# Two modulations' matrix products move from a SwiGLU stage into the attention stage, which is rearranged

### What is the reference?

```python
def ada_params(c, w, b):
    mod = jax.nn.silu(c) @ w + b
    shift, scale, gate = jnp.split(mod, 3, axis=-1)
    return shift[:, None, :], scale[:, None, :], gate[:, None, :]

def modulated_residual(x, c, g, w_mod, b_mod, fn):
    shift, scale, gate = ada_params(c, w_mod, b_mod)
    h = rms_norm(x, g) * (1 + scale) + shift
    return x + gate * fn(h)

def dilated_attention_mixer(h, positions, w_qkv, w_o):
    ...
    qkv = (h @ w_qkv).reshape(b, s, 3, nh, HEAD_DIM)
    q = rope(qkv[:, :, 0], positions).reshape(b, s, N_GROUPS, HEADS_PER_GROUP, HEAD_DIM)
    k = rope(qkv[:, :, 1], positions).reshape(b, s, N_GROUPS, HEADS_PER_GROUP, HEAD_DIM)
    v = qkv[:, :, 2].reshape(b, s, N_GROUPS, HEADS_PER_GROUP, HEAD_DIM)
    outs, lses = [], []
    for g, (window, dil) in enumerate(ATTN_GROUPS):
        o, l = dilated_group_attention(q[:, :, g], k[:, :, g], v[:, :, g], dil, window // dil)
        outs.append(o)
        lses.append(l)
    alpha = jax.nn.softmax(jnp.stack(lses, axis=2), axis=2)
    o = jnp.stack(outs, axis=2) * alpha[..., None].astype(h.dtype)
    return o.reshape(b, s, ATTN_WIDTH) @ w_o

def swiglu(h, w_gate, w_up, w_down):
    return (jax.nn.silu(h @ w_gate) * (h @ w_up)) @ w_down
```

### What was edited?

- The units of `fourth` and `fifth` (36) leave the SwiGLU and stand behind the attention's 12 in the stream of weights. TensorE takes them up in between: 12 in the rotation, 12 among the scores, 6 ahead of the first transposes, 6 among the values. They have a semaphore of their own. Their last steps (copy, turn, bias) move into the output projection.
- The masked double copies of the queries are gone: the scores of two heads are products with 64-row operands in the two halves of the array's rows, two heads in turn. The values of two heads are products in the two halves of its columns, also in turn.
- The mask of the attention is loaded in the block of the rotation, into another place.
- Scores are kept negated, so that the minimum is the exponential's bias and its negation is left out.
- Four buffers for transposed probabilities in place of two; outputs are copied in the block of the values, two tiles as soon as four heads are done.

```diff
-    def __init__(self, k, groups, c, width, bank):
+    def __init__(self, k, groups, c, width, bank, done=None):
         self.k, self.groups, self.c, self.width, self.bank = k, groups, c, width, bank
+        self.done = done or k.mm
         self.units = groups * KD // 4
-        self.at = 7 if width == 1 else width * (groups - 1)
+        self.at = 7 if width == 1 else 22
         part = self.at + 32
...
                            start=v == 0, stop=v == self.units - 1, skip_group_check=True)
-        mm.then_inc(k.mm.sem, 1)
+        mm.then_inc(self.done.sem, 1)
...
         self.units = sum(m.units for m in each)
+        self.done = each[0].done if each else None
...
             v -= m.units
+class Filling:
+    def __init__(self, k, ada, place):
+        self.k, self.ada, self.place, self.given = k, ada, place, 0
+        self.done, self.base = ada.done, ada.done.base
+        self.done.base += ada.units
+    def some(self, pe, n):
+        for v in range(self.given, min(self.given + n, self.ada.units)):
+            self.ada.unit(pe, self.place + v, v)
+            self.given += 1
+    def refill(self, sp, first=0, n=None):
+        k = self.k
+        for v in range(first, self.ada.units if n is None else first + n):
+            u = self.place + v
+            sp.wait_ge(self.done.sem, self.base + v + 1)
+            sp.dma_start(k.ring[:, k.slot(u), :], k.a["weights"][k.unit + u + RING]).then_inc(k.w_in[k.slot(u)], 16)
+    def wait(self, eng, n=None):
+        eng.wait_ge(self.done.sem, self.base + (self.ada.units if n is None else n))
...
-def stage_out_residual(k, x, gate, rms, finish=None):
+def stage_out_residual(k, x, gate, rms, finishes):
...
             def before(o):
-                if o == 1 and finish:
-                    finish.tensor(pe)
+                if o % 2 and o // 2 < len(finishes):
+                    finishes[o // 2].tensor(pe)
                 if o >= 4:
...
         def _(dve):
-            if finish:
-                finish.vector(dve)
             for o in range(8):
+                if o % 2 == 0 and o // 2 < len(finishes):
+                    finishes[o // 2].vector(dve)
                 dve.wait_ge(k.mm.sem, k.mm.at(out_done[o]))
...
         def _(act):
-            if finish:
+            for finish in finishes:
                 finish.scalar(act)
...
     seven = Seven(k, p, k.H[:, :, LAT], S, 7680, done)
-    ends = [sum(m.units for m in ada.each[:n + 1]) - 1 for n in range(3)]
-    turn = {next(u for u in range(KF) if p.at(u) > p.place[1, ends[n]]): n for n in range(2)}
     with nc.Block() as block:
...
                     ada.unit(pe, place, v)
-                if u in turn:
-                    finishes[turn[u]].tensor(pe)
...
                 if o == 7:
-                    finishes[2].tensor(pe)
+                    finish.tensor(pe)
             gemm(k, pe, 8, KF, lambda kk: A[:, kk, :], lambda o: k.ps[:, o % 4, 0:S],
...
                     second_half(u - 1)
-                if u in turn:
-                    act.wait_ge(k.mm.sem, k.mm.at(unit_done[p.place[1, ends[turn[u]]]]))
-                    finishes[turn[u]].scalar(act)
                 seven.product_done(act, u, seven.P2)
...
-def stage_attention(k, pre):
+def stage_attention(k, pre, ada):
...
     W = k.W
-    q2 = W[:, 0:16 * S].rearrange("p (o t) -> p o t", o=16)
+    q = W[:, 0:8 * S].rearrange("p (o t) -> p o t", o=8)
     kT = W[:, 16 * S:24 * S].rearrange("p (o t) -> p o t", o=8)
...
+    mask = k.H[:, 0:6, LAT]
     owner = [t // KD for t in range(16 * KD)] + [16 + u for u in range(4) for _ in range(UT)]
...
     k.unit += 12
+    fill = Filling(k, ada, 0)
     with nc.Block() as block:
+        @block.sync
+        def _(sp):
+            sp.dma_start(mask, k.a["attn_mask"]).then_inc(k.dma.sem, 16)
+            fill.refill(sp, 0, 12)
+            sp.wait_ge(k.dma.sem, k.dma.at(16))
         @block.tensor
...
                 pe.matmul(k.ps[:, o % 4, 0:S], lhsT=k.prot, rhs=raw[:, o, :], start=True, stop=True).then_inc(k.mm.sem, 1)
+                if o % 4 != 3:
+                    fill.some(pe, 1)
...
                 dve.wait_ge(k.dve.sem, k.dve.at(o + 1))
-                if o < 8:
-                    link(dve.tensor_tensor(tmp, tmp, rot, ALU.add))
-                    for h in range(2):
-                        link(dve.tensor_scalar(q2[:, 2 * o + h, :], tmp, k.v("hmask", h), None, ALU.mult))
-                else:
-                    link(dve.tensor_tensor(kT[:, o - 8, :], tmp, rot, ALU.add))
+                link(dve.tensor_tensor(q[:, o, :] if o < 8 else kT[:, o - 8, :], tmp, rot, ALU.add))
             link.close()
+    k.dma.base += 16
     k.dve.base += 16
...
-    mask = k.H[:, 0:6, CTX]
-    mx = k.sm[:, 0:30]
     sums = k.sm[:, 32:62]
...
     nmx = k.sm[:, 128:158]
+    pt = lambda h: k.H[:, 2 * (h % 4):2 * (h % 4) + 2, CTX]
     with nc.Block() as block:
...
         def _(sp):
-            sp.dma_start(mask, k.a["attn_mask"]).then_inc(k.dma.sem, 16)
-            sp.wait_ge(k.dma.sem, k.dma.at(16))
+            fill.refill(sp, 12, 12)
...
         def _(pe):
-            for h in range(NHEAD):
-                if h >= 4:
-                    pe.wait_ge(k.dve.sem, k.dve.at(h - 3))
+            for o in range(8):
+                heads = range(2 * o, min(2 * o + 2, NHEAD))
+                if o >= 2:
+                    pe.wait_ge(k.dve.sem, k.dve.at(heads[-1] - 3))
                 for b in range(2):
-                    mm = pe.matmul(k.ps[:, h % 4, b * S:(b + 1) * S], lhsT=q2[:, h, b * P:(b + 1) * P],
-                                   rhs=kT[:, h // 2, :], start=True, stop=True)
-                mm.then_inc(k.mm.sem, 1)
+                    for h in heads:
+                        rows = slice(64 * (h % 2), 64 * (h % 2) + 64)
+                        mm = pe.matmul(k.ps[:, h % 4, b * S:(b + 1) * S], lhsT=q[rows, o, b * P:(b + 1) * P],
+                                       rhs=kT[rows, o, :], start=True, stop=True)
+                        if b:
+                            mm.then_inc(k.mm.sem, 1)
+                if 0 < o < 7:
+                    fill.some(pe, 2)
...
         def _(dve):
-            link = Link(k.dvel, dve)
-            dve.wait_ge(k.dma.sem, k.dma.at(16))
             for h in range(NHEAD):
...
                 dve.wait_ge(k.mm.sem, k.mm.at(h + 1))
-                dve.scalar_tensor_tensor(Pm[:, h, :, :], k.ps[:, h % 4, :].rearrange("p (b s) -> p b s", b=2), 0.125,
-                                         mask[:, 2 * g:2 * g + 2, :], ALU.mult, ALU.add).then_inc(k.dve.sem, 1)
+                dve.scalar_tensor_tensor(Pm[:, h, :, :], k.ps[:, h % 4, :].rearrange("p (b s) -> p b s", b=2), -0.125,
+                                         mask[:, 2 * g:2 * g + 2, :], ALU.mult, ALU.subtract).then_inc(k.dve.sem, 1)
                 dve.wait_ge(k.dve.sem, k.dve.at(h + 1))
-                link(dve.tensor_reduce(mx[:, 2 * h:2 * h + 2], Pm[:, h, :, :], axis=AX.X, op=ALU.max))
-                dve.tensor_scalar(nmx[:, 2 * h:2 * h + 2], mx[:, 2 * h:2 * h + 2], -1.0, None, ALU.mult).then_inc(k.pool.sem, 1)
-            link.close()
+                dve.tensor_reduce(nmx[:, 2 * h:2 * h + 2], Pm[:, h, :, :], axis=AX.X, op=ALU.min).then_inc(k.pool.sem, 1)
...
                 for b in range(2):
-                    act.activation(Pm[:, h, b, :], Pm[:, h, b, :], ACT.Exp, bias=nmx[:, 2 * h + b:2 * h + b + 1],
+                    act.activation(Pm[:, h, b, :], Pm[:, h, b, :], ACT.Exp, bias=nmx[:, 2 * h + b:2 * h + b + 1], scale=-1.0,
                                    accum_out=sums[:, 2 * h + b:2 * h + b + 1]).then_inc(k.act.sem, 1)
...
             act.activation(lse, sums, ACT.Ln)
-    k.dma.base += 16
     k.mm.base += NHEAD
...
     with nc.Block() as block:
+        @block.sync
+        def _(sp):
+            fill.refill(sp, 24)
         @block.vector
...
             part = lambda t, g: t[:, 10 * g:10 * g + 10]
-            link(dve.tensor_tensor(lse, lse, mx, ALU.add))
+            link(dve.tensor_tensor(lse, lse, nmx, ALU.subtract))
             link(dve.tensor_tensor(top, part(lse, 0), part(lse, 1), ALU.max))
...
             link.close()
+            dve.memset(k.H[64:128, 7, LAT], 0.0)
+            for j in range(4):
+                dve.wait_ge(k.pel.sem, k.pel.at(min(4 * j + 4, NHEAD)))
+                for o in (2 * j, 2 * j + 1):
+                    r = P if o < 7 else 64
+                    dve.tensor_copy(k.H[0:r, o, LAT], k.ps[0:r, 2 + j, (o % 2) * S:(o % 2) * S + S])
...
                 act.wait_ge(k.mm.sem, k.mm.at(h + 1))
-                if h >= 2:
-                    act.wait_ge(k.pel.sem, k.pel.at(h - 1))
-                act.activation(k.H[:, 0:2, CTX] if h % 2 == 0 else k.H[:, 2:4, CTX],
+                if h >= 4:
+                    act.wait_ge(k.pel.sem, k.pel.at(h - 3))
+                act.activation(pt(h),
                                k.ps[:, h % 2, :].rearrange("p (b s) -> p b s", b=2), ACT.Copy).then_inc(k.act.sem, 1)
...
```

(72 more changed lines are left out.)

### What did one profiled run look like?

One profiled execution on the slowest core, in us unless ns is written; L12 is line 12 of the kernel. 1 busy time (PEld: TensorE's weight loads), 2 busy tenths in 40 slices (PEclk: granted clock), 3 DMA queues, 4 the chain that ended last, 5 costly groups with the idle time before them and its releaser, 6 DMA issues. The chain is left out here.

```text
span 3396.2 us, 55035 instructions
## 1 busy us (share of the span) xinstructions
PE 3149.0 (93%) x24450; PEld 1936.3 (57%) x24450; DVE 1034.7 (30%) x2279; ACT 590.4 (17%) x1334; POOL 225.4 (7%) x198
## 2 busy tenths in 40 slices
PE   7999996899999999899988999999898888888998
PEld 5888784633333333354765544444644777777887
DVE  4355015311000110032163333410313555551560
ACT  1010012200000000041243200000202443432100
POOL 0000000000000000000121100000001222130000
PEclk8999997899999999989989899999798999898999
DMA  9778841179998899811002133333211000004340
GB/s 376 301 277 344 323 161 58 56 295 385 382 374 351 349 390 393 355 38 62 2 1 112 50 149 124 124 118 142 73 39 52 14 25 14 14 3 187 124 149 13
DMA packets 88495, 577.08 MB, mean 170 GB/s; under 512 B 9536, under 2 KB 15936, under 8 KB 20672
## 3 DMA queue, kind: packets, MB, share of 16 engines
q1 hardware_dynamic: 84800, 568.27, 42.9%
q10 hardware_dynamic: 3456, 5.24, 0.4%
HBM read 567.19 MB, written 6.29 MB: 169 GB/s over the span
## 5 line engine op out<-in xcount | busy, mean ns | idle before, releaser
L267 PE MATMUL ps<-H,ring 128*128 128x256 f32 (+1 forms) x2480 | 807.9, 489 | 15.6 <-ACT H L557 8.9
L267 PEld LDWEIGHTS ps<-H,ring 128*128 128x128 f32 x2480 | 481.1, 195 | 339.8 <-issue 300.1
L267 PE MATMUL ps<-W,ring 128*128 128x256 f32 (+1 forms) x1616 | 498.4, 470 | 12.1 <-DVE W L2916 8.0
L1765 PE MATMUL ps<-ring,W 128*32 128x512 f32 (+1 forms) x2816 | 461.4, 594 | 1.7 <-ACT H L1824 1.7
L267 PEld LDWEIGHTS ps<-W,ring 128*128 128x128 f32 x1616 | 308.8, 192 | 204.1 <-issue 174.1
L1765 PEld LDWEIGHTS ps<-ring,W 128*32 128x32 f32 (+1 forms) x2816 | 142.5, 123 | 306.6 <-issue 304.0
L1788 PE MATMUL ps<-ring,W 128*64 128x512 f32 (+1 forms) x1408 | 231.1, 594 | 0.0
L2046 DVE SCALAR_TENSOR_TENSOR W<-ps,vec,W 128x189 f32<-128x189 f32 (+3 forms) x396 | 173.2, 437 | 14.0
L1788 PEld LDWEIGHTS ps<-ring,W 128*64 128x64 f32 (+1 forms) x1408 | 70.9, 123 | 156.9 <-issue 156.9
L3441 POOL TENSOR_TENSOR ring<-ring 128x512 f32<-128x512 f32 x96 | 124.6, 1314 | 527.7 <-DVE ring L3465 460.0
L1873 DVE TENSOR_TENSOR H<-ps,H 128x256 f32<-128x256 f32 x66 | 28.0, 424 | 303.2 <-ACT H L1815 303.2
(11 more groups left out here) (429 smaller groups left out, 3220.3 us busy)
## 6 DMA issues: line engine op xcount, KB each, us to landing
ring<-weights SPq DMA_DIRECT2D x528, 1024.0 KB, 7.7
rkv<-W ACTq DMA_DIRECT2D x16, 256.0 KB, 2.0
ring<-rkv SPq DMA_DIRECT2D x8, 512.0 KB, 3.6
X<-tokens SPq DMA_DIRECT2D x2, 1024.0 KB, 8.8
ring<-rw_tiles SPq DMA_DIRECT2D x8, 256.0 KB, 2.7
rkv<-W ACTq DMA_DIRECT2D x8, 128.0 KB, 2.5
ring<-rkv SPq DMA_DIRECT2D x8, 128.0 KB, 3.6
out<-X SPq DMA_DIRECT2D x8, 128.0 KB, 1.9
```

Source lines behind the costliest of these rows:

```text
L267: mm = pe.matmul(out(o), lhsT=k.ring[:, k.slot(at), p * P:(p + 1) * P], rhs=rhs(kk), start=kk == 0, stop=kk == kt - 1)
L1765: mm = pe.matmul(ps[at:at + n, r, :], lhsT=moe.Hg[:, kt, FIRST * e + first:FIRST * e + first + n], rhs=w[e][:, kk * WIDE:(kk + 1) * WIDE], ...
```

### How fast was the old version?

| stretch of the trace (us) | what runs | TensorE busy | VectorE busy | ScalarE busy | granted clock | DMA share | GB/s |
|---|---|---|---|---|---|---|---|
| 235.0 to 472.0 | SwiGLU, most of it | 233.79 | 68.84 | 23.98 | 0.99 | 0.77 | 298 |
| 472.0 to 528.5 | queries, keys, values | 56.50 | 0.00 | 5.25 | 1.00 | 0.41 | 149 |
| 528.5 to 558.5 | rotation | 15.86 | 24.53 | 2.60 | 0.63 | 0.10 | 35 |
| 558.5 to 588.5 | scores | 18.71 | 21.81 | 18.11 | 0.84 | 0.08 | 27 |
| 588.5 to 623.5 | combination, values, copies | 25.88 | 13.58 | 11.55 | 0.84 | 0.00 | 1 |
| 623.5 to 660.0 | output projection | 33.38 | 6.24 | 6.42 | 0.87 | 0.35 | 130 |

### Faster or slower?

Faster: a run takes 1.6% less time than it did.

The changed kernel took 3343.3 us (median of 4 runs, 3342.2 to 3345.7) beside 3397.8 us before (3394.5 to 3398.6): 54.5 us less, ratio 0.9842 with a 95% interval of 0.9825 to 0.9859. The forecast was 3352 us with a range of 3340 to 3367.

What follows compares the result with a forecast made beforehand. TensorE was taken to bound the SwiGLU, but not the attention, where VectorE holds rotation, scores and softmax. 3398.5 - 33 (SwiGLU) - 15.5 (attention) + 2 (back) = 3352 us, 8 times in 10 between 3340 and 3367.

Steps and rivals of the forecast that it cites:

- The SwiGLU, forecast 33 us less: SwiGLU, TensorE-bound: 36 of 48 modulation units leave, 18 pairs at 1.85 us each, 33 us less.
- VectorE's sums end soon enough not to replace them: SwiGLU: vector sums for the next block don't become the limit once the pairs leave, though with little to spare.
- The rotation, forecast 6 us less: Attention's rotation: removing the head-mask products, 5.6 us busy with 0.6 idle, saves 6 us.
- Scores to transposes, forecast 7 us less and about 2 back: Attention's scores and softmax: mask wait 4.5 us and negations 2.5 us less; about 2 us come back.
- these six might run a little late for the transfers: Ahead of the transposes: 25 units must stream in 67 us, so the six fills there may run a little late.
- The halves should roughly pay for the fills among scores and values: Attention's scores and values: paired array halves save roughly what the modulation units placed there cost.
- Values and copies were forecast 2.5 us shorter: Attention's values: most of the output copies' block, 2.4 us busy in seven of eight copies, goes: 2.5 us.
- Two modulation ends cost 1 us, a warm TensorE saves as much: Output projection: two modulation ends cost another 1 us, about what a TensorE kept warm there saves.
- The slower end, transfers one after another at 7.7 us each: Attention: 25 units don't stream and need 193 us, 113 us more, about 3462 us; chance of slower 0.03.

### Why the time fell by 54.5 us, and where the prediction was right or off

**The main cause.** The gain has two halves of about equal size. With the units moved and the rest of the attention as before except for the early load of the mask, the kernel took 3367.8 us, 29.6 us less (ratio 0.9914, 0.9897 to 0.9930). With the attention rearranged, the mask loaded early as well and the units left in the SwiGLU, it took 3368.0 us, 29.5 us less (0.9913, 0.9893 to 0.9933). Together they gave 54.5 us. The single largest term is the work of TensorE taken out of the SwiGLU: its stretch with queries, keys and values went from 358.9 to 321.5 us. The attention could take those 36 units because TensorE had been busy for only 60.0 of its 94.5 us and the DMA engines had moved only 20 GB/s. It is now busy for 72.7 of 81.3 us and they move 408:

```profile
528.50:623.00 94.50, 60.01 (x214) 33.55 (x212) 59.92 (x162) 32.27 (x84) 0.00 (x0) 0.78 0.06 20
```

```profile
490.30:571.60 81.30, 72.67 (x502) 29.61 (x501) 52.41 (x131) 31.53 (x85) 0.00 (x0) 0.94 0.99 408
```

(the attention behind queries, keys and values, before and after: length, then PE, PEld, DVE, ACT and POOL busy, granted clock, DMA share, GB/s).

**The SwiGLU, forecast 33 us less: right in mechanism, too small in size.** The forecast took the 1.85 us that a pair of units occupies, times 18. The measured price of a pair is the difference of two block periods, 8.30 us with it and 6.26 us without, 2.04 us: 18 pairs make 36.7 us, and two of the modulations' last steps on TensorE (0.81 us each, 242.11 to 242.92 in the timeline before) left with them. That makes 38.3 us; measured were 37.4 us. The missed 0.2 us of a pair lie in the change between full-width products and those of 32 columns, 0.1 us on each side. The Trainium skill, in "TensorEngine Tiling (Array Packing)", section "Key Properties", says that changing the tiling mode drains TensorE; the trace agrees, with that 0.1 us as its size here.

**"VectorE's sums end soon enough not to replace them": right.** Without a pair in the block, the last sum ends at 219.14 us and the product that waits for it starts at 219.29:

```profile
218.45 0.69 DVE L998 TENSOR_TENSOR W<-ring,W 128x512 f32<-128x512 f32 x1
```

The margin is 0.15 us, so taking still more TensorE work out of such a block would soon gain nothing; no run tried that.

**The rotation, forecast 6 us less: right, but for the units.** It went from 28.7 to 23.3 us, 5.4 us less, with 12 units inside. Without units it took 22.5 us, so 12 units cost it 0.8 us.

**Scores to transposes, forecast 7 us less and about 2 back: 2.0 us measured.** The block of the scores became 5.8 us shorter (31.33 to 25.58 us from its first product to the first step of the combination); without units it was 6.4 us shorter, close to the 7 of the forecast. The six units ahead of the transposes gave 3.8 back. Two things were misjudged. First, the 12.8 us that TensorE was idle there were taken as room for six units, but they lie on both sides of a block's end. The units wait for the end, and only 4 us remain from there to where the transposes could begin. Second, they run after an idle time of 4.4 us and at a mean clock of 0.67, between the levels of 1.2 and 2.4 GHz, and take 7.8 us; three pairs at full clock, 1.85 us each, would take 5.6. The forecast also said that these six might run a little late for the transfers. In the changed kernel TensorE did not wait for a transfer there. It did when three of the six were placed before the block's end: units came every 2.5 us, and from the rotation to the projection the trace was only 0.8 us shorter.

**"The halves should roughly pay for the fills among scores and values": right for the scores, too low for the values.** The halves are those of the array, in which the products of two heads now run side by side. Values and copies were forecast 2.5 us shorter and were 5.9 us shorter, 29.2 to 23.3 us, with six units among them. Without units they took 18.3 us. The eight instructions of two heads take 1.02 us where four of one head took 1.01, so each of seven pairs saves 1.0 us, and the copies behind the values are gone but for the last, so that TensorE idles 1.1 us ahead of the projection and not 3.7. The six units cost 5.0 us. The Trainium skill, in "TensorEngine Tiling (Array Packing)", section "Key Properties", says that different tiles can load weights and multiply in parallel; the trace agrees, with the 1.02 us for two heads. The kernel with the units but without the rest of the rearrangement took 39.3 us from the scores to the transposes and 33.3 us for the values, against 33.4 and 23.3. Among its scores a head with its unit occupied TensorE for 2.06 us, in the changed kernel two heads with two units for 2.92 (520.37 to 523.29 in its timeline), 1.46 a head; so there the halves make the difference. The order within a pair does not matter: with all products of the first head issued ahead of those of the second, the eight instructions took 1.02 us as well.

**"Two modulation ends cost 1 us, a warm TensorE saves as much": both terms too low.** The projection and its norm were 1.0 us shorter where no change was forecast. With the attention rearranged and no units they were 3.3 us shorter: the same 128 products took 27.9 us at the full clock against 30.6 us at 0.91. The modulation ends and what goes with them cost the other 2.3 us.

**The sum.** Up to the router the profiled kernel is 52.5 us shorter where the forecast had 46.5. Of the 6 us, 4.4 are the SwiGLU's stretch, 0.9 lie ahead of it and 0.7 in the attention and projection (14.2 us shorter where 13.5 were forecast). That last agreement is in part luck: the rotation and the scores to the transposes fell 3.6 us short of their forecasts, the values and the projection went 4.4 us beyond theirs. A further 3.1 us appear in the code behind the router, which is the same; that code took between 2733.5 and 2737.2 us in the traces of six kernels, so they are not put down to the change. The slower end, transfers one after another at 7.7 us each, did not come: 25 units streamed at 2.5 us each, somewhat faster than the 2.7 us that had been worked out.

The two halves of the change, each alone, add up to 59 us and not to 54.5. The stretches show where they overlap: in the old attention the units cost the rotation nothing, the scores to the transposes 4.0 us, the values 4.1 us and the output projection 0.5 us, in the rearranged one 0.8, 4.5, 5.0 and 2.3 us. The faster attention hides less, and the projection's full clock, which either half brings nearer, can be gained only once. These make 4.0 of the 4.6 us by which the sum of the two gains is too large; the rest is not explained.

Two things were not separated by a run. One is the early load of the mask, which both of these kernels have. VectorE's first sum begins 3.4 us sooner after the first score product than before in the rearranged kernel and 4.4 us sooner in the one with the units alone; in the latter TensorE sets the pace of the scores, so there it is probably worth little. The other is how the values' 5.9 us split. An estimate from the timelines: seven pairs at 1.0 us and 2.6 us less idle time behind them, less six units at 1.0 us each, make 3.6 us. Most of the remaining 2.3 us would be the clock: the first 4.1 us of this stretch ran at a mean of 0.51 before, and now all of it runs at the full clock.

### What carries over to other kernels?

Price the work that you take out of a saturated engine by the difference of two periods, with it and without it, not by its own length: here 2.04 us against 1.85. Before you fill an idle stretch, look where block ends cut it and what arrives meanwhile from memory: 12.8 us of idle time held 4 us of room, and the ring was filled again at 2.5 us a unit. Narrow products of two heads cost what one head costs here when they stand together, with no full-array product between them, and when the data of both heads is ready.

### What was not expected of the hardware?

- Switching TensorE between full-width products and 32-column ones cost 0.1 us each way in a stream without waits.
- Two products in one half of the array followed by two in the other took as long (1.02 us for eight instructions) as the four issued in turn.
- DMA sustained 422 GB/s over 33 us, where the SwiGLU before had shown 343 GB/s at a share of 0.87.
